# Narrow experts in a mixture-of-experts layer: two more width classes, with their products split over two halves of the array's columns

## The diff under test

Two width classes, 96 and 112, are put ahead of the others, so the list of classes now has eight entries. In a class under 128 tokens each product of a 128 x 128 block of weights becomes two: the first loads 64 columns of weights and writes the output partitions 0 to 63, the second the other 64 columns and partitions 64 to 127. Both read the same 96 or 112 columns of tokens. Classes from 128 tokens up issue what they issued before.

```diff
-WIDTHS = (128, 136, 144, 160, 192, GROUP)
+WIDTHS = (96, 112, 128, 136, 144, 160, 192, GROUP)
...
+            def parts_of(N):
+
+                return [slice(0, P // 2), slice(P // 2, P)] if N < P else [slice(0, P)]
+
             def up(n, N, ahead):
...
                         for k in range(DC):
-                            last = nc.tensor.matmul(PU[:, c % 4, side, 0:N], w1[c // 2][:, k, side, (c % 2) * P:(c % 2 + 1) * P],
-                                                    hT[:, k, 0:N], start=(k == 0), stop=(k == DC - 1))
+                            for rows in parts_of(N):
+                                cols = slice((c % 2) * P + rows.start, (c % 2) * P + rows.stop)
+                                last = nc.tensor.matmul(PU[rows, c % 4, side, 0:N], w1[c // 2][:, k, side, cols],
+                                                        hT[:, k, 0:N], start=(k == 0), stop=(k == DC - 1))
...
-                with pe.If(known(following) > 0):
+                with pe.If(known(following) > WIDTHS.index(P)):
...
                     for k in range(FC):
                         if c == 0 and k == FC - 1:
                             pe.wait_ge(q["act_ready"], 8 * n + 8)
-                        last = nc.tensor.matmul(PY[:, pair % 2, c % 2, 0:N], w2[c // 4][:, k, (c % 4) * P:(c % 4 + 1) * P],
-                                                act_T[:, k, 0:N], start=(k == 0), stop=(k == FC - 1))
+                        for rows in parts_of(N):
+                            cols = slice((c % 4) * P + rows.start, (c % 4) * P + rows.stop)
+                            last = nc.tensor.matmul(PY[rows, pair % 2, c % 2, 0:N], w2[c // 4][:, k, cols],
+                                                    act_T[:, k, 0:N], start=(k == 0), stop=(k == FC - 1))
```

## The program it belongs to

```python
D_MODEL = 1024; SEQ = 1024; N_EXPERTS = 32; TOP_K = 4; D_FF = 1024
def moe_ffn(h, wr, br, w1, b1, w2, b2):
    logits = (hf @ wr + br).astype(jnp.float32)
    top_v, top_e = lax.top_k(logits, TOP_K)
    gate = jax.nn.softmax(top_v, axis=-1)
    ...
    def expert_block(args):
        tok, g, e = args
        u = h_pad[tok] @ w1[e] + b1[e]                 # 1024 -> 2 x 1024
        glu = jnp.minimum(u[:, :D_FF], SWIGLU_LIMIT)
        lin = jnp.clip(u[:, D_FF:], -SWIGLU_LIMIT, SWIGLU_LIMIT)
        act = glu * jax.nn.sigmoid(SWIGLU_ALPHA * glu) * (lin + 1.0)
        y = act @ w2[e] + b2[e]                        # 1024 -> 1024
        return y * g[:, None].astype(y.dtype)
```

## Where the time went without the edit

| | |
|---|---|
| median of 3 runs | 3242.36 us (3240.63 to 3244.08) |
| profiled execution | 3244.61 us, span 3242.8 us |
| PE busy | 2918.1 us (90%) |
| PEld busy (weight loads) | 2385.8 us (74%) |
| DVE busy | 1492.3 us (46%) |
| ACT busy | 674.0 us (21%) |
| mean granted TensorE clock | 0.949 |

### Its profile

How to read it: one execution, slowest core, us unless ns; L and a number is a source line. 1 busy time by engine, 2 the same in 40 slices (tenths; PEclk the granted TensorE clock), 3 DMA queues, 4 the chain that set the end, 5 groups by cost and what they waited for, 6 DMA issues and landing times. The chain is left out here.

```text
span 3242.8 us, 60236 instructions
## 1 busy us (share of the span) xinstructions
PE 2918.1 (90%) x23553; PEld 2385.8 (74%) x23554; DVE 1492.3 (46%) x3993; ACT 674.0 (21%) x1457; POOL 288.8 (9%) x468
## 2 busy tenths in 40 slices
PE   7977999888888888795999999999999999999985
PEld 4555554335655656453999999999999999999984
DVE  3423666315666565344444454444444444434321
ACT  2213555312223222122111111111111111111000
POOL 0000000001110101113110011001011010101001
PEclk9986999989999999897999999999999999999998
DMA  4000000010000000341999999998999988978731
GB/s 175 0 3 13 1 1 1 7 44 2 21 2 21 2 21 2 138 161 63 327 303 303 302 314 300 303 299 267 301 306 289 305 277 279 293 238 257 230 108 32
DMA packets 389425, 511.82 MB, mean 158 GB/s; under 512 B 20600, under 2 KB 300824, under 8 KB 389272
## 3 DMA queue, kind: packets, MB, share of 16 engines
q1 hardware_dynamic: 368984, 440.39, 41.2%
q0 software_dynamic: 18848, 64.53, 7.6%
q10 hardware_dynamic: 1440, 4.74, 0.4%
HBM read 471.57 MB, written 38.04 MB: 157 GB/s over the span
## 5 line engine op out<-in xcount | busy, mean ns | idle before, releaser
L524 PE MATMUL x_PU<-x_hT,w 128*128 128x128 f32 (+5 forms) x8192 | 1016.0, 287 | 35.5 <-issue 34.3
L524 PEld LDWEIGHTS x_PU<-x_hT,w 128*128 128x128 f32 x8192 | 1002.0, 193 | 50.5 <-issue 41.5
L570 PE MATMUL x_PY<-x_act_T,x_w 128*128 128x128 f32 (+5 forms) x4096 | 517.3, 285 | 0.0
L570 PEld LDWEIGHTS x_PY<-x_act_T,x_w 128*128 128x128 f32 x4096 | 501.7, 191 | 3.1
L654 ACT ACTIVATE x_sig<-x_glu 128x256 f32<-128x256 f32 x256 | 106.7, 417 | 1343.2 <-DVE x_glu L682 1343.2
L682 DVE TENSOR_SCALAR x_glu<-x_PU,x_bias 128x256 f32<-128x256 f32 x256 | 123.9, 484 | 515.5 <-PE x_PU L524 515.5
L699 DVE TENSOR_SCALAR x_yT<-x_PY,x_bias 128x256 f32<-128x256 f32 x256 | 112.1, 480 | 370.7 <-PE x_PY L570 370.7
L753 POOL DMA_INDIRECT out_rows<-x_ysb,x_idx_out x54 | 86.7, 1606 | 1378.4 <-DVE x_ysb L711 1258.4
L1721 PE MATMUL f_PX<-xnT,f_W 128*128 128x512 f32 x384 | 172.3, 608 | 6.1 <-DMA f_W<-in_w_in 6.1
L1721 PEld LDWEIGHTS f_PX<-xnT,f_W 128*128 128x128 f32 x384 | 74.6, 196 | 100.8 <-issue 93.8
L949 PE MATMUL p_PP<-w_nsa,xnT 128*128 128x512 f32 (+1 forms) x384 | 141.7, 529 | 3.0 <-ACT gates L990 1.5
(11 more groups left out here) (824 smaller groups left out, 3626.5 us busy)
## 6 DMA issues: line engine op xcount, KB each, us to landing
w<-in_moe_w SPq DMA_DIRECT2D x256, 1024.0 KB, 7.7
x_w<-in_moe_w SPq DMA_DIRECT2D x64, 2048.0 KB, 7.7
f_W<-in_w_in SPq DMA_DIRECT2D x12, 512.0 KB
w_nsa<-in_w_in SPq DMA_DIRECT2D x8, 652.0 KB, 13.7
yT<-in_x SPq DMA_DIRECT2D x8, 512.0 KB, 7.0
yT<-in_nsa_cmp_w SPq DMA_DIRECT2D x2, 2048.0 KB, 11.8
wout<-in_w_out SPq DMA_DIRECT2D x8, 512.0 KB, 13.5
x<-in_x ACTq DMA_DIRECT2D x8, 512.0 KB
```

What stands on the lines that cost most here:

```text
L524: last = nc.tensor.matmul(PU[:, c % 4, side, 0:N], w1[c // 2][:, k, side, (c % 2) * P:(c % 2 + 1) * P], hT[:, k, 0:N], start=(k == 0), sto ...
L570: last = nc.tensor.matmul(PY[:, pair % 2, c % 2, 0:N], w2[c // 4][:, k, (c % 4) * P:(c % 4 + 1) * P], act_T[:, k, 0:N], start=(k == 0), st ...
```

## On the chip

Run time went up by 0.56%.

The changed kernel takes 3260.69 us (median; 3254.79 to 3261.75) against 3241.49 us for the kernel before on the same chip: slower, ratio 1.0056, 95% interval 1.0039 to 1.0074. The profiled execution has a span of 3259.1 us.

A forecast was written before the change was run, and what follows sets the result against it. The prediction took TensorE to bound the expert pass, then the transfers once products were split: 18 us plus up to 20 us, less small costs, taken as 24 us of gain, so 3218 us, range 3192 to 3262 us.

The forecast's parts named there:

- TensorE bounds the expert pass at 46.1 us an expert in the narrowest class: Expert pass, narrowest class: TensorE is busy 97.6 us of 100, and 868 records in 100 us make 46.1 us an expert.
- Eight experts fit 112 tokens or fewer: Class of 128, 14 experts averaging about 106 tokens: an estimated 8 fit 112 tokens.
- The weight load of 128 columns is the floor below 128 token columns: Unsplit matmul records below 128 tokens: the 128-column weight load keeps them from the stream's 93 or 80 ns.
- Halves overlap, so a block costs about 200 ns and an expert 41 us at 112 and 36 us at 96: Split blocks: two streams in four hide, about 2 x 100 ns instead of 227; about 41 or 36 us an expert.
- The streams of 93 and 80 ns: Narrow records: the token stream alone would want 93 ns at 112 columns, 80 at 96, from about 0.8 ns a column.
- The transfers then bind at 43.9 us an expert, as they move 323 GB/s: Narrow experts after the split: transfers of 14.2 MB an expert at 323 GB/s bind at 43.9 us, giving 18 us gain.
- A lower clock and the jumps over two more classes cost a little: Around the narrow experts: waits, a lower clock after them and jumps over two more classes cost a little; 24 us remain.
- 38 us of gain: Narrow experts, before small costs: 8 x 2.2 = 18 us, plus up to 20 us on weights loaded ahead.
- 24 us of gain in all: Whole kernel: 24 us gained after small costs, so 3218 us; chance 0.60 of faster by over 0.2%.
- The strongest way to the other side: the four loads of a block stay serial, 240 ns a block, 3262 us: Split blocks, milder form of halves not overlapping: 240 ns a block, 20 us lost, 3262 us; slower overall had chance 0.30.

## Review

### Why the prediction was wrong: the work got faster, the program did not fit

The change predicted as a gain of 24 us (3218 us, range up to 3262) came out 19 us slower, 3260.69 us, ratio 1.0056 (1.0039 to 1.0074): within the range, and on the other side of the kernel before.

**The main cause is instruction fetch.** TensorE's program is fetched in packets of 16 KB, blocks of 256 instructions. The split doubles a narrow expert's products, so one pass of the loop of a narrow class is 1,622 instructions. Placed as the change places it, the loop of class 96 touches 8 blocks and is fetched anew for each expert (18 packets in 100 us, about two experts), with TensorE idle 11 to 14 us at the start of each after the first; the equally long loop of class 112 touches 7 blocks and isn't. With 32 semaphore increments ahead of the loops, and no work changed, both touch 7 and the kernel took 3214.7 us, ratio 0.9917 (0.9887 to 0.9947) to the kernel before; with 144, the loop of class 112 touches 8, the gaps moved to that class, and it took 3279.6 us. So the place of this loop in the program is worth some 45 us (3260.7 against 3214.7 us, or by the ratios 1.4%), more than the whole forecast gain, and the 3214.7 us still hold 6 us for the 32 increments. The Trainium skill ("Runtime: NRT & Kernel Launch", Instruction fetch mechanics) gives TensorE room for 2,048 instructions, refilled in blocks of 256. The traces show packets of that size; the room that a loop could count on was smaller here, as 1,622 instructions were fetched anew in six of seven repeated passes when they touched 8 blocks, and in none when they touched 7. The same section says that a taken branch to a target outside a window of two pages waits for a fetch; here TensorE branched back over more than six blocks with 0.5 us of idle time and no packet, so for this engine the measurement decides otherwise.

Point by point:

- *TensorE bounds the expert pass at 46.1 us an expert in the narrowest class.* Right: the kernel before started such experts 46.35 us apart.
- *Eight experts fit 112 tokens or fewer.* Nine do: four in class 96, five in class 112.
- *The weight load of 128 columns is the floor below 128 token columns.* Right. With both classes but no split, a record cost 114 to 116 ns at 112 and at 96 columns, as against 113.5 ns at 128 before. The Trainium skill ("TensorE: Matmul & The Clock Gate", LDWEIGHTS) has a weight load's time go by its columns, which makes an estimated 107 ns for 128. The records agree in that they stay just above it at any width from 96 to 128 tokens.
- *Halves overlap, so a block costs about 200 ns and an expert 41 us at 112 and 36 us at 96.* Right: 49.1 ns a record at 112 columns, 197 ns a block; experts 41.1 us apart at 112, and 36.1 us at 96 where the loop wasn't fetched anew. The streams of 93 and 80 ns that the prediction set beside this were a little low: a whole record cost 123.5 ns at 144 columns and 223 ns (57.1/256) at 256, 0.86 to 0.87 ns a column, so 96 to 98 ns at 112 and 82 to 84 at 96. In a full stream a split block takes twice that, 193 ns (24.75/128) and 167 ns (21.34/128): of its four records, two are hidden. The Trainium skill ("TensorEngine Tiling (Array Packing)", Key Properties) says that different tiles load and multiply in parallel; by these numbers they do.
- *The transfers then bind at 43.9 us an expert, as they move 323 GB/s.* Wrong: with the loops moved by 32 instructions the queues moved 354 and 349 GB/s over windows of 100 us, and the experts came every 36.1 and 41.1 us. The highest mean rate of the kernel before was taken for a ceiling, though slices of 2.5 us in its own trace reach 348 to 408 GB/s. At 41.1 us the transfers kept up (an expert moves 14.4 MB, 350 GB/s). At 36.1 us that would want 399 GB/s, so the four experts of class 96 lived in part on weights loaded ahead, and whether more of them could follow so fast isn't shown.
- *A lower clock and the jumps over two more classes cost a little.* This is the step that failed, by two terms. The sum left at most 14 us for all of it (38 us of gain, 24 forecast). The two classes alone, without the split, cost about 30 us (3271.2 against 3238.7 us; ratio 1.0087, 1.0053 to 1.012): 15 us from the first expert's code into the loops, over the programs of two classes, about 5 us at each of two changes of class, and slower products after each. The term that was missing altogether is the length of the loop in blocks, some 45 us. In steps between measured kernels, by their medians: 3238.7 before, + 32.5 for the classes, - 56.5 for the split in a loop that stays on the chip (3214.7, with 32 increments), + 46 for the place of the loop as changed, 3260.7 us. By the ratios the steps are 28, 55 and 45 us.
- *24 us of gain in all.* The kernel with the loops moved took 3214.7 us, close to the forecast 3218, and that is luck: the split brought more than was forecast, as the transfers were no ceiling, and the classes cost more.
- *The strongest way to the other side: the four loads of a block stay serial, 240 ns a block, 3262 us.* The time is almost that, and the reason is not: a block costs 197 ns. That the rival's number came out is no evidence for it.

The clock made the stalls dearer. In class 96 of the changed kernel the granted clock was 0.50, the lower level of 1.2 GHz, while TensorE stood almost idle from 1649 to 1654 us; it was still 0.50 from 1654 to 1658 us, with TensorE busy throughout, and 1.00 again from 1664 us on. An expert's up products, but for the first four records, took 22.8 to 23.9 us there; without the gaps all of them took 21.34 us. So each gap of 11 to 14 us costs some 2 us more in the products that follow it.

Three matters stay open. GpSimd and VectorE still ask for "class above 0" when they decide on the second half of the output rows; with two classes put ahead of 128, ten more experts add a half of padding rows (64 instead of 54 scatters). No kernel was run without that, but the traces leave it little: TensorE waits 20.1 us for VectorE in the kernel before and in the one with two classes and no split, and the stretch behind TensorE's last product grew by under 2 us. Why the second expert of class 112 was free of a gap with 144 increments isn't known, nor why the gap of the others came after 17 records and not after about 11.

### What to carry to other kernels

A loop on TensorE has a length in instruction blocks as well as a time. Count its instructions before doubling its products, count the blocks that it touches where it lies, and look at the instruction queue's packets inside a loop: in the steady state there should be none. Idle time put down to "issue" that came at the start of each pass and again some records later was this fetch here; moving the code by a few instructions tests it in one run.

Code that isn't executed costs as well: two jumps, past one specialised copy each, were worth 13 to 15 us here, whether a copy had the split or half as many instructions; seven such jumps in place of one long one cost 35 us more, and each change of class about 5 us. A further class must earn more than that.

### What the runs showed of the hardware

- A loop of 1,622 instructions of TensorE ran from what was already on the chip when it touched 7 blocks of 256 instructions (no instruction packet in 100 us), and was fetched wholly anew, in about nine packets of 16 KB, in six of seven repeated passes when it touched 8. The stall was 9 to 14 us an expert, with the weights' transfers on the same DMA engines.
- Products of 64 weight columns on alternate halves of the array overlap in float32: a block of four records took 193 ns at 112 token columns (24.75 us for 128 blocks) and 167 ns at 96 (21.34 us), two streams' time for four, where whole blocks took 225 to 232 ns at any width from 96 to 128.
- An increment of a semaphore by TensorE's queue cost about 0.16 us (18.3 us for 112 of them).
